# A decoder layer's memory heads: states summed beside the key projection

**Trace summary.** One profiled execution on the slowest core, in us unless ns is written; L12 is line 12 of the kernel. 1 busy time (PEld: TensorE's weight loads), 2 busy tenths in 40 slices (PEclk: granted clock), 3 DMA queues, 4 the chain that ended last, 5 costly groups with the idle time before them and its releaser, 6 DMA issues.

```text
span 829.9 us, 8850 instructions; the slowest of 8 cores (810.7 to 829.9 us)
## 1 busy us (share of the span) xinstructions
PE 681.2 (82%) x3228; PEld 551.6 (66%) x3228; DVE 393.4 (47%) x672; ACT 280.2 (34%) x524; POOL 275.9 (33%) x244
## 2 busy tenths in 40 slices
PE   3858969999899999999999976972066658998696
PEld 1326758788678778788888865962065537887684
DVE  1084656622850202810007778541178766777523
ACT  1152445423230112321102334531043336666630
POOL 1366354112611113321110149804054243334620
PEclk9867878889999999999999998995586769999998
DMA  8934333114322112331111255655761223352411
GB/s 226 324 85 118 77 105 111 39 39 132 121 93 72 39 51 77 102 127 52 38 51 64 76 166 168 220 149 75 129 254 52 101 102 133 122 204 102 155 49 51
DMA packets 29485, 92.35 MB, mean 111 GB/s; under 512 B 3882, under 2 KB 6186, under 8 KB 25858
## 3 DMA queue, kind: packets, MB, share of 16 engines
q1 hardware_dynamic: 22514, 69.23, 28.1%
q0 software_dynamic: 6928, 22.55, 8.4%
HBM read 72.76 MB, written 19.01 MB: 111 GB/s over the span
## 4 chain that ended last, share of the span: by engine, by line
PE 53%; DVE 20%; DMA 11%; ACT 6%; issue 5%; POOL 2%; SPq 1%; DVEq 0%; ACTq 0%; POOLq 0%
PE ps L492 28%; PE ps L506 9%; DMA late_land<-scratch_g_max 4%; PE ps L1506 3%; PE ps L1557 3%; DVE conv L887 3%; DMA ada_land<-in_w_ada 3%; PE ps L1522 2%; PE ps L468 2%; PE ps L1486 2%; DVE ks_lo L292 2%; DVE h_lo L827 2%; DVE conv L883 2%; PE ps L553 2%; DVE xb L819 1%
## 5 line engine op out<-in xcount | busy, mean ns | idle before, releaser
L492 PE MATMUL ps<-g_hi,h_hi 128*128 128x512 f32 x384 | 159.9, 416 | 24.3 <-issue 10.3
L492 PE MATMUL ps<-g_hi,h_lo 128*128 128x512 f32 x384 | 157.6, 410 | 0.0
L492 PE MATMUL ps<-g_lo,h_hi 128*128 128x512 f32 x384 | 157.4, 410 | 0.0
L492 PEld LDWEIGHTS ps<-g_hi,h_hi 128*128 128x128 f32 x384 | 76.3, 199 | 46.5 <-issue 15.5
L506 PE MATMUL ps<-h_hi,ks_hi 128*128 128x512 f32 (+2 forms) x288 | 98.4, 342 | 7.8 <-ACT ubuf L647 6.0
L506 PE MATMUL ps<-h_lo,ks_hi 128*128 128x512 f32 (+2 forms) x288 | 97.0, 337 | 0.0
L506 PE MATMUL ps<-h_hi,ks_lo 128*128 128x512 f32 (+2 forms) x288 | 96.9, 336 | 0.0
L492 PEld LDWEIGHTS ps<-g_hi,h_lo 128*128 128x128 f32 x384 | 76.5, 199 | 17.9
L492 PEld LDWEIGHTS ps<-g_lo,h_hi 128*128 128x128 f32 x384 | 76.6, 199 | 17.4 <-issue 0.3
L506 PEld LDWEIGHTS ps<-h_hi,ks_hi 128*128 128x128 f32 x288 | 55.6, 193 | 14.7 <-ACT ubuf L647 5.4
L638 ACT ACTIVATE stag<-ps 128x512 f32<-128x512 f32 x32 | 19.0, 597 | 135.2 <-PE ps L492 132.4
(11 more groups left out here) (245 smaller groups left out, 1281.1 us busy)
## 6 DMA issues: line engine op xcount, KB each, us to landing
land<-in_w_tiles SPq DMA_DIRECT2D x48, 256.0 KB, 4.2
ada_land<-in_w_ada SPq DMA_DIRECT2D x8, 1024.0 KB, 23.2
xb<-in_xT SPq DMA_DIRECT2D x16, 512.0 KB, 5.1
bias<-scratch_g SPq DMA_DIRECT2D x8, 1024.0 KB, 5.0
land<-in_w_groups SPq DMA_DIRECT2D x24, 256.0 KB, 3.4
scratch_k_f<-stag POOLq DMA_DIRECT2D x16, 256.0 KB, 2.8
scratch_k_m<-ubuf POOLq DMA_DIRECT2D x16, 256.0 KB, 2.7
scratch_v_f<-stag POOLq DMA_DIRECT2D x16, 256.0 KB, 2.7
```

What stands on the lines that cost most here:

```text
L492: ins = pe.matmul(bank, x[:, k, tok], w[:, k, :], start=(k == 0 and x is h_hi and w is g_hi), stop=(k == KT - 1 and x is h_lo))
```

**Starting point.**

| | us |
|---|---|
| median of 3 runs | 830.56 |
| lowest, highest run | 824.36, 869.97 |
| profiled execution, its own time | 831.77 |
| span of the profiled core (3), slowest of 8 | 829.9 |
| spans of all cores | 810.7 to 829.9 |

**Task.**

```python
h = rms_norm(x, norm_g) * (1 + scale) + shift          # scale, shift, gate = c @ w_ada + b_ada
u = h @ w_in                                           # split into the columns of both branches
# memory branch (mLSTM), 4 heads x 128
q, k = split(silu(causal_conv4(concat(m_q, m_k))));  k = k / sqrt(128)
C = f_t * C + exp(i_t) * outer(k_t, v_t);  n = f_t * n + exp(i_t) * k_t     # in chunks, with a running maximum
h_m = sigmoid(m_o) * (C q_t) / max(|n . q_t|, 1)
y_m = head_layer_norm(h_m) * silu(m_z)
# attention branch (FoX), 8 heads x 64
p = softmax(rms(q) . rms(k) / 8 + F_t - F_s, causal);  y_f = (p @ v) * silu(f_z)
out = x + gate * (concat(y_m, y_f) @ w_out)
```

**Modification.**

- The order of units: all group units come first, then the 16 key units, then the own tiles.
- The memory values are multiplied by their gate weight and split in stage one, while they are taken from PSUM, and stored as pairs (128 hi and 128 lo columns). The attention values are split there too, and stage two loads them as they are used.
- Key blocks no longer go to DRAM. Each is transposed in PSUM two units later (`turn_keys`), split, and multiplied one unit after that with the four value tiles (`add_state`), inside the key units: `beside(n)` issues this after the first six of a unit's 24 matmuls. A state product is now three passes of 130 columns where it was two of 260. The state of the early block is read off after a head's second block, that of the late one after the fourth.
- Scores, numerators, division and the statistics of the layer norm run inside the own tiles from the seventh on. Their buffers, attention's first keys, values and bias, the sum for the output gate and later all of attention's buffers lie in columns of h that no own tile reads (`dead_columns`).
- The rows for decay and weight are written in one piece each, and their broadcast is issued when the key units are over.
- The first tap of the convolution moves from VectorE to ScalarE; the convolution has two buffers.
- Stage two keeps of the memory heads only root, normalization, transpose and gate, beside attention's first head; the loop over memory heads is gone.

The core of the diff:

```diff
 def projection_order():
-    units = [("group", FK, t) for t in range(TT)] + [("key", KM0, b) for b in range(TB)]
-    units += [("group", FV, t) for t in range(TT)] + [("key", KM0 + 1, b) for b in range(TB)]
-    units += [("group", MV, t) for t in range(TT)] + [("key", KM0 + m, b) for m in (2, 3) for b in range(TB)]
+    units = [("group", g, t) for g in (FK, FV, MV) for t in range(TT)]
+    units += [("key", KM0 + m, b) for m in range(M_HEADS) for b in range(TB)]
     return units + [("own", QM0 + i, 0) for i in range(OWN_TILES)]
 
...
+TURNED_IN = {j + 2: j for j in range(KEYS - 1)} | {KEYS + 2: KEYS - 1}
+SUMMED_IN = {j + 3: j for j in range(KEYS - 2)} | {KEYS + 2: KEYS - 2, KEYS + 4: KEYS - 1}
+SPLIT_AT = {j + 1: j for j in range(KEYS - 1)} | {KEYS + 1: KEYS - 1}
+EARLY_HIGH_AT = {4 * m + 4: m for m in range(M_HEADS)}
+EARLY_LOW_AT = {4 * m + 5: m for m in range(M_HEADS)}
+LATE_SUM_AT = {4 * m + 6: m for m in range(M_HEADS - 1)} | {KEYS + 4: M_HEADS - 1}
+LATE_LOW_AT = {4 * m + 7: m for m in range(M_HEADS - 1)} | {KEYS + 5: M_HEADS - 1}
+PREPARED_AT, SCORED_IN, WEIGHTED_AT, WEIGHTED_LOW_AT = KEYS + 4, KEYS + 7, KEYS + 7, KEYS + 8
+GATE_TURNED_IN, NUMERATORS_IN, DIVIDED_AT = KEYS + 10, KEYS + 11, KEYS + 12
...
+        def load_values(j):
+            m, b = divmod(j, TB)
+            count = 3 if b == TB - 1 else 4
+            if j >= 2:
+                sp.wait_ge(state_done, j - 1)
+            src = scratch["v_m"][m, :, 4 * b:4 * b + count, :].rearrange("p t (z d) -> p t z d", z=2)
+            sp.dma_start(v_ring[:, j % 2, 0:count, :, 0:M_DH].bitcast(F32), src).then_inc(v_landed[j % 2], 16)
+
...
+        sp.wait_ge(unit_done, K_FIRST + KEYS)
+        sp.wait_ge(rows_stored, 3 * 16)
+        for i, tile in enumerate(("w_inter", "decay")):
+            sp.dma_start(room[tile], scratch["own_rows"][i:i + 1, :].rearrange("o (s n) -> o s n", n=NB).broadcast_to([P, 2, NB])
+                         ).then_inc(rows_landed, 16)
...
+        def turn_keys(j):
+            pe.wait_ge(key_ready, j + 1)
+            if j:
+                pe.wait_ge(k_low, j)
+            else:
+                pe.wait_ge(gates_copied, TB)
+            for i in range(4):
+                ins = pe.transpose(ps[:, BANK_TURN, i * P:(i + 1) * P], convolved[j % 2][:, i * P:(i + 1) * P], ident)
+            ins.then_inc(k_turned, 1)
+
+        def add_state(j):
+            m, b = divmod(j, TB)
+            pe.wait_ge(v_landed[j % 2], (j // 2 + 1) * 16)
+            pe.wait_ge(v_filled, j + 2)
+            pe.wait_ge(k_low, j + 1)
+            if m and b == 0:
+                pe.wait_ge(c_done, 2 * m - 1)
+            elif m and b == 1:
+                pe.wait_ge(c_sum, m)
+            elif j == 0:
+                pe.wait_ge(gates_copied, TB)
+            for i in range(3 if b == TB - 1 else 4):
+                t = 4 * b + i
+                r = int(t >= OWN_T[0])
+                dst = ps[:, BANK_STATE + r, m % 2 * AUG:(m % 2 + 1) * AUG]
+                for z, (k, v) in enumerate(((kw_hi, 0), (kw_hi, 1), (kw_lo, 0))):
+                    ins = pe.matmul(dst, k[:, i * P:(i + 1) * P], v_ring[:, j % 2, i, v, :], start=(z == 0 and t in (0, OWN_T[0])),
+                                    stop=(z == 2 and t in (OWN_T[0] - 1, OWN_T[1] - 1)))
+            ins.then_inc(state_done, 1)
...
+        def numerators(m):
+            pe.wait_ge(c_done, 2 * M_HEADS)
+            pe.wait_ge(pm_done, m + 1)
+            pe.wait_ge(vo_landed, M_HEADS * 16)
+            pe.wait_ge(vo_ones, 3)
+            if m >= 2:
+                pe.wait_ge(hidden_ready, m - 1)
+            for r in range(OT):
+                dst = ps[:, BANK_STATE + m % 2, r * AUG:(r + 1) * AUG]
+                cut = slice(r * P, (r + 1) * P)
+                v = 4 * m + 2 * r
+                terms = [("qw_hi", caug[:, m, r, 0, :]), ("qw_hi", caug[:, m, r, 1, :]), ("qw_lo", caug[:, m, r, 0, :])]
+                terms += [("pm_hi", room["v_own"][:, v, 0:AUG]), ("pm_hi", room["v_own"][:, v + 1, 0:AUG]), ("pm_lo", room["v_own"][:, v, 0:AUG])]
+                for z, (left, right) in enumerate(terms):
+                    tile = room[left][:, m, :] if left.startswith("pm") else per_head(room[left], m)
+                    ins = pe.matmul(dst, tile[:, cut], right, start=(z == 0), stop=(z == len(terms) - 1))
+            ins.then_inc(num_done, 1)
...
+        def beside(n):
+
+            j = n - K_FIRST
+            if j in SUMMED_IN:
+                add_state(SUMMED_IN[j])
+            if j in TURNED_IN:
+                turn_keys(TURNED_IN[j])
+            if SCORED_IN <= j < SCORED_IN + M_HEADS:
+                memory_scores(j - SCORED_IN)
+            if NUMERATORS_IN <= j < NUMERATORS_IN + M_HEADS:
+                numerators(j - NUMERATORS_IN)
+            if GATE_TURNED_IN <= j < GATE_TURNED_IN + M_HEADS:
+                turn_gate(j - GATE_TURNED_IN)
...
+                    if t == 0:
+                        wait_chain(act, "vector", "gcols")
+                    for m in range(M_HEADS):
+                        act.activation(out[:, m, 0, :], src[:, m, :], ACT.Copy, scale=gcols[:, 0, m * TT + t:m * TT + t + 1]).then_inc(v_high, 1)
...
+        def key_high(j):
+            act.wait_ge(k_turned, j + 1)
+            if j:
+                act.wait_ge(state_done, j)
+            else:
+                act.wait_ge(unit_done, K_FIRST)
+            act.activation(kw_hi, ps[:, BANK_TURN, :], ACT.Copy).then_inc(k_high, 1)
...
+                if kind == "weighted":
+                    for m in range(M_HEADS):
+                        ins = dve.scalar_tensor_tensor(out=out[:, m, 1, :], in0=src[:, m, :], scalar=gcols[:, 0, m * TT + t:m * TT + t + 1],
+                                                       in1=out[:, m, 0, :].bitcast(F32), op0=ALU.mult, op1=ALU.subtract)
+                else:
...
+        def key_low(j):
+            dve.wait_ge(k_high, j + 1)
+            if j:
+                dve.wait_ge(state_done, j)
+            dve.tensor_sub(kw_lo, ps[:, BANK_TURN, :], kw_hi.bitcast(F32)).then_inc(k_low, 1)
...
-        def load_own_rows(name, row):
-            by_head = scratch[name].rearrange("(h c) t -> h c t", c=CORES)
-            for r in range(OT):
-                src = by_head[0:M_HEADS, CORES // OT * (r + 1) - 1, OWN - P:]
-                sp.dma_start(row[:, :, r * P:(r + 1) * P], src.unsqueeze(0).broadcast_to([P, M_HEADS, P])).then_inc(rows_landed, 16)
...
-        load_own_rows("w_inter", w_row)
-        sp.wait_ge(gate_ready, 1)
-        load_own_rows("g_max", g_row)
...
-        for m in range(M_HEADS):
-
-            for g in range(G):
-                transpose_keys(m, g)
-            if m:
-                numerators(m - 1)
-            state(m, 0)
-            if m == 0:
-                pe.wait_ge(gate_ready, 1)
-            memory_scores(m)
-            state(m, 1)
-            state(m, 2)
-            output_gate(m)
-            state(m, 3)
-            if m:
-                hidden_columns(m - 1)
-
-        pe.wait_ge(kw_ready, G * M_HEADS)
...
-        def value_high(m, half):
-            act.wait_ge(vm_landed[half], (m + 1) * 16)
-            if m >= 2:
-
-                act.wait_ge(num_done, m - 1)
-            tiles = slice(half * HALF_T, (half + 1) * HALF_T)
-            act.activation(vaug[m % 2][:, tiles, 0:M_DH], vm_in[:, tiles, :], ACT.Copy).then_inc(va_high, 1)
...
-        def pair_values_high(n):
-            act.wait_ge(vt_landed, (n + 1) * 16)
-            if n >= 2:
-                act.wait_ge(pv_done, STEPS * 2 * (n - 1))
-            v = vt_in[:, :, :].rearrange("p t (h d) -> p t h d", h=2)
-            for h in range(2):
-                act.activation(vf[n % 2][:, :, h, 0:F_DH], v[:, :, h, :], ACT.Copy).then_inc(v_high, 1)
-
...
```

More of the change, by code:

```diff
@@ L157, in low_engine, with group_pieces @@
 def low_engine(n):
-    return "gpsimd" if LOADS[n][0] == "group" else "vector"
+    kind, i, piece = LOADS[n]
+    if kind == "own" and QM0 + 3 <= i < O0 and piece == 1:
+        return "gpsimd"
+    return "gpsimd" if (kind, i) == ("group", FK) else "vector"
 def low_count(n):
     return sum(low_engine(m) == low_engine(n) for m in range(n + 1))
[L167 to L173, removed]
+def group_pieces(i):
+    first = LOADS.index(("group", i, 0))
+    return range(first, first + KT)
 def next_tile_pieces(n):
@@ L179, in next_tile_pieces @@
     tiles = []
-    if kind == "group" and part == 1:
-        tiles = [1] if i == FV else [2, 3] if i == MV else []
+    if kind == "group":
+        tiles = {(MV, 1): [0], (MV, 3): [1]}.get((i, part), [])
     elif kind == "key":
-        tiles = {(KM0 + 2, 1): [4], (KM0 + 3, 0): [5], (KM0 + 3, TB - 1): [6]}.get((i, part), [])
+        tiles = {(KM0 + 1, 0): [2], (KM0 + 2, 0): [3], (KM0 + 2, 1): [4], (KM0 + 3, 0): [5], (KM0 + 3, TB - 1): [6]}.get((i, part), [])
     elif kind == "own":
         tiles = [TILE_ORDER.index(i) + 3]
```

(112 more changed lines are left out.)

1260 lines of the change are left out of this document (645 added, 615 removed).

**Effect.** Change in run time: -8.1%.

| | before | after |
|---|---|---|
| median us | 830.03 | 761.83 |
| lowest, highest run | 824.36, 869.97 | 758.75, 789.85 |
| profiled execution, its own time | 831.77 | 761.48 |
| spans of its cores | 810.7 to 829.9 | 744.0 to 759.7 |

The ratio is 0.919 with a 95% interval of 0.912 to 0.926: 8.1% faster, 68 us. One execution of each kernel (869.97 and 789.85 us) fell in a slower state of the chip, and the ratio leaves these two out.

What follows compares the result with a forecast made beforehand. The prediction held the kernel bound first by TensorE, then by waits, where the change acts. Terms: 121 - 14 - 27 - 10 - 6 + 5 = 69 us, so 831 - 69 = 762 us, range 735 to 792.

Steps and rivals of the forecast that it cites:

- The serial stretch: From the own tiles' end (553.5 us) to attention's first scores (674.4 us): the change takes out 121 us.
- the turn back: Turn from own tiles into attention: about 6 us added for attention's key transposes and splits.
- The forecast's other side: Key units wait some 4 us each for splits, own tiles 37 us for row broadcast: 862 us; chance of slower 0.02.
- Price of states and transposes: Key units: 180 half-width state products add 27 us, sixteen blocks of four transposes 14 us.
- The 0.85 us: Time of four transposes, used to price the sixteen transposed blocks in the key units at 14 us.
- The 1.23 us for eight products of 260 columns: Row used to price the 180 half-width state products: at most 28 us, 27 taken.
- Own tiles: Scores, numerators and the engines' finishing work add an estimated 10 us over the present 78 us.
- The argument that the stretch was already waiting: Own tiles: 168 matmuls take 20.2 us, the rest already waits, so added work costs only 10 us.
- Attention: Attention no longer splits its values: an estimated 5 us gained.

**Why the prediction was right, and where its steps missed.**

The forecast was 762 us (735 to 792) and the kernel takes 761.83. The serial stretch went as forecast, but the total fits to 0.2 us by luck, because errors of opposite sign cancel; so it must be read term by term. "Stage" below is the median over eight cores of the profiled executions.

**The serial stretch goes.** The forecast took 121 us between the end of the own tiles and attention's first scores out and put 6 us for the turn back. Measured: the stage fell from 121.7 to 7.1 us. This is the main cause: 114.6 us of serial time are gone, and the same work costs 17.8 us more in the value and key units, 21.7 us more in the own tiles, and 8.6 us more in attention and output. It works because the two halves were bound by different things. In the memory heads TensorE had a granted clock of 0.57 and 0.71 and waited; with half of the state's matmuls left out of the old kernel its time did not change (ratio 0.9995, 0.9967 to 1.0023), while VectorE was busy for 50 of 60 us there. In the key and group units TensorE was busy for 246.7 of 247 us and VectorE for 73. The page Perfetto Trace Analysis of the Trainium skill, section Optimization Strategy, says that regimes with different contended engines may be improved by interleaving them; these traces agree.

**What the serial stretch was made of.** Loading the own rows in one piece each, and nothing else, took the old kernel to a ratio of 0.971: 26 us of the stage were one broadcast in 512-byte pieces. Leaving out GpSimd's splitting of the values as well took 11 us more from the stage, and VectorE was busy for 11 us less in it: an operation of 334 ns took 2,390 ns when it ran beside that splitting. The remaining 85 us are the chain of a memory head from engine to engine, VectorE ahead; this part was read from the chain of waits and not taken apart further. The forecast's other side had two parts. Every key unit would wait for its block to be split: that did not happen, TensorE was busy for 120.4 of 120.4 us there. And the broadcast would cost its 37 us again: that came near where the packing was undone: with 512-byte pieces in the changed kernel it took 788.5 us, a ratio of 0.958, TensorE waiting 29.1 us for tile weights queued behind the rows. The forecast did not see that the packing alone kept this from happening.

**Price of states and transposes: too high.** The forecast had 27 us for 180 state products and 14 us for sixteen blocks of transposes. The products take 1.29 us for twelve, 0.1075 us each, 19.4 us for all, and four transposes 0.46 us instead of 0.85, about 7 us. The step that failed is the choice of rows: one at half clock, and one of eight matmuls that holds a slow start. The 0.85 us were attention's transposes at a granted clock of 0.51, while the same trace has four transposes of the memory keys at full clock in 0.45 us (first the stretch with the clock, then the row of the chain):

```profile
688.00:689.50 1.50, 1.50 (x10) 1.50 (x8) 0.85 (x3) 0.50 (x1) 0.00 (x0) 0.51 0.00 0
```

```profile
606.31 0.45 PE ps L1400 x4
```

The 1.23 us for eight products of 260 columns held a first one at half pace (0.22 us to the next start) and the end of the last; between them they started every 0.12 us. That the work is paid and not hidden was right: with two of three passes left out of the changed kernel, a unit is 0.89 us shorter and the stage of values and keys 8.9 us.

**Own tiles: too low.** The forecast added 10 us; 21.7 were measured. On core 3 the stage grew from 78.6 to 101.4 us, and TensorE's idle time in it stayed at 15 us (78.5 - 63.6 before; 93.0 - 78.3 after, the 8.4 us ahead of that stretch being without a gap). So the growth is in TensorE's busy time. About 17 us of it are added matmuls: scores, numerators and transposes, with 4.4 us among them for the last key blocks' states and transposes, which the forecast had counted with the key units. The rest, on this core 6 us, is that the same 480 matmuls of the own tiles took longer, 66.6 us instead of 60.8, as the granted clock of the stage was 0.87 instead of 0.93; in the median over the cores this is 2.6 us and idle time 2.3. The argument that the stretch was already waiting, so that work would fit into the waits, failed: the waits stayed and the work came on top.

**Attention: the wrong sign.** The forecast gave back 5 us for values that are no longer split there. Attention with the output took 158.8 us instead of 150.2. Values now land straight in the operand buffers, so their loads wait for these to be free, and all loads behind them in the one in-order queue wait too. With the third head's bias loaded ahead of the second pair's values, TensorE's wait of 9.5 us was gone and the stage 5.0 us shorter, but x now stood ahead of the output weights, ScalarE waited 7.9 us for them, and the kernel was not measurably faster (ratio 0.918). Of the two waits the first was shown by experiment; 3.6 of the 8.6 us stay without a shown cause.

**How they cancel.** For states, transposes and own tiles together the forecast had 51 us and 39.5 were measured, 11.5 too much; for attention it had 5 us of gain and 8.6 us of loss were measured, 13.6 too little. The stages ahead of the change's reach were 1.9 us shorter, which no term of the forecast had, and make up the rest to within 0.4 us.

**What to carry to other kernels.**

Look for a stretch in which the matmul engine idles and another in which it never does, and move the first into the second: the price is then the matmuls' full-clock time. It can be read before the change, if the row is taken from a stretch at full clock and from the middle of a series, start to start: rows at half clock gave 0.85 us here for what then took 0.46. Before that, look at what the idle stretch waits for: over a third of this gain (26 of 68 us) came from storing a row so that its broadcast reads it in one piece. When a buffer is taken closer to its use, check every load that stands behind its wait in the same queue.

**What was not expected of the hardware.**

- **Narrow matmuls hardly get cheaper.** At full clock a 130-column matmul of the key units takes 0.1075 us (1.29 us for twelve), a 256-column one of the old own tiles 0.120 us (20.2 us for 168) and a 512-column one 0.234 us (5.61 us for 24). The 260-column ones of the kernel before start every 0.12 us at full clock:

```profile
605.42 0.28 PE L1419 MATMUL ps<-vaug,kw_hi 128*128 128x260 f32 x1
605.54 0.28 PE L1419 MATMUL ps<-vaug,kw_lo 128*128 128x260 f32 x1
```

  So three passes of 130 columns over 60 tiles cost 19.4 us, and two of 260 would cost an estimated 14.4 us (120 at 0.12): the narrower passes are the dearer ones.
- **512-byte pieces are slow in a broadcast.** 0.93 MB moved in 22 us, 42 GB/s, with the engines 62% busy. With the row in one piece a load of 512 KB landed after 11.4 us in the old kernel, amid traffic of 264 GB/s, and after 7.0 us in the changed one. The Trainium skill, page DMA: Bandwidth & Descriptors, section Specifications, puts the least transfer for line rate at 512 B; here pieces of just that size were far from it, and the measurement decides. The row in one piece is also read once for each of 128 partitions, so repeated reading alone is not the reason; what is was not tried further.
- **VectorE beside GpSimd.** A tensor-scalar of 128 columns took 334 ns alone and 2,390 ns when it began while GpSimd was in a subtraction of 2.36 us, with whose end it ended (16 of 64 on the eight cores, all that began so); a sum of 130 columns (`csum`) took 354 and 2,358 ns in the same way. The Trainium skill, page SBUF — State Buffer, section Who interferes with whom, says that a VectorE instruction in a two-port mode, which a tensor-scalar can enter, and one of GpSimd share a port pair, and that the first holds it for its whole length; the trace agrees for this operation. The first normalization of each pair, which began 0.21 us before GpSimd, was not lengthened (334 ns).
- **Cores of one execution differ in clock.** In the attention-key units of the kernel before, 70 to 197 us, cores 0 (first row) and 3 (second) run the same code:

```profile
70.00:197.00 127.00, 115.78 (x470) 89.13 (x469) 64.08 (x72) 54.12 (x107) 42.59 (x41) 0.96 0.31 85
```

```profile
70.00:197.00 127.00, 118.39 (x436) 93.92 (x437) 64.86 (x69) 49.55 (x97) 42.27 (x37) 0.81 0.29 80
```

Core 3, the slowest and the one profiled, had a granted clock of 0.81 against 0.96 and ended these units 8.5 us later. Core 2, its neighbour, had 0.82 there, and the other six 0.96 or 0.97. A comparison of core 3 with core 3 alone would have put 9 us (135.9 to 126.5) down to the change in units that it does not touch; hence the medians over eight cores. What sets a pair of cores back was not found.
